# The order of two groups of gathers in one step of a retrieval layer

## The edit

Within a step Pool issues the up rows of the step four before in front of the down rows of the step. The last step keeps the old order. All buffers, waits and the other engines' programs are the same.

```diff
-            for n in range(NSTEP):
-                gather_down(n)
+            for n in range(NSTEP - 1):
                 for m in at_step.get(n, ()):
                     gather_up(m)
+                gather_down(n)
+            gather_down(NSTEP - 1)
+            for m in at_step[NSTEP - 1]:
+                gather_up(m)
```

## The program it belongs to

```
s = jnp.einsum('thsd,hskd->thsk', qv, keys)
sv, si = lax.top_k(s, PEER_TOPK)
...
fv, fi = lax.top_k(cand.reshape(PEER_BLOCK, PEER_HEADS, PEER_TOPK * PEER_TOPK), PEER_TOPK)
eidx = jnp.take_along_axis(cidx.reshape(...), fi, axis=-1)
g = jax.nn.softmax(fv, axis=-1)
u = expert_down[eidx]
act = jax.nn.gelu(jnp.einsum('thkd,td->thk', u, xb).astype(f32), approximate=False) * g
v = expert_up[eidx]
return jnp.einsum('thk,thkd->td', act.astype(v.dtype), v)
```

## Where the time went without the edit

| what | before |
|---|---|
| time, median of 3 (range) | 2133.27 us (2126.73 to 2138.43) |
| the profiled execution: time, span | 2136.03 us, 2134.3 us |
| PE busy | 1262.8 us (59%) |
| DVE busy | 1405.0 us (66%) |
| Pool busy | 1064.3 us (50%) |
| moved by DMA | 696.11 MB, of it 545.33 MB in Pool's queue |
| gathers of down rows (L1880) | 512, 964 ns each on Pool, median 12.0 us to landing |
| gathers of up rows (L1900) | 512, 957 ns each on Pool, median 12.1 us to landing |

### Profiler output for the unedited kernel

The page is one execution under the profiler, slowest core; times in us unless marked ns, Lnnn a source line. Parts: engine busy times, 40 slices in busy tenths (PEclk is TensorE's granted clock), DMA queues, the critical chain, the costliest instruction groups (busy, mean ns, idle before and its releaser), DMA issues.

```text
span 2134.3 us, 20935 instructions
## 1 busy us (share of the span) xinstructions
PE 1262.8 (59%) x6676; PEld 749.9 (35%) x6676; DVE 1405.0 (66%) x3357; ACT 432.9 (20%) x920; POOL 1064.3 (50%) x1103
## 2 busy tenths in 40 slices
PE   5987799766757788767546748852323432323234
PEld 2855566653546555434324415520000100000000
DVE  3679992373477765567876677558675777677630
ACT  4111432440223221233310012211010110110000
POOL 1012221000144665567666566567757677777764
PEclk9899889878878899888769878976666656656657
DMA  9155455627397999999999999999989999999987
GB/s 296 53 164 192 140 183 173 196 81 242 124 339 291 396 402 397 395 404 398 402 406 393 400 378 397 398 393 409 410 322 410 381 409 410 410 409 409 407 342 284
DMA packets 260328, 696.11 MB, mean 326 GB/s; under 512 B 23743, under 2 KB 109847, under 8 KB 259119
## 3 DMA queue, kind: packets, MB, share of 16 engines
q0 software_dynamic: 149760, 545.33, 64.9%
q1 hardware_dynamic: 109346, 148.91, 20.9%
q10 hardware_dynamic: 1112, 0.53, 0.1%
HBM read 685.74 MB, written 9.08 MB: 326 GB/s over the span
## 4 chain that ended last, share of the span: by engine, by line
DMA 23%; POOL 17%; issue 10%; DVE 10%; PE 10%; DVEq 1%; ACT 1%; POOLq 0%; SPq 0%; ACTq 0%
DMA arena<-in_expert_up_dram,rows 16%; POOL arena L1880 9%; POOL arena L1900 8%; DMA arena<-in_expert_down_dram,expert 6%; DVE arena L2558 4%; PE ps L2219 4%; PE ps L2251 3%; DMA arena<-in_w_in_dram 1%; PE ps L2227 1%; DVE arena L2605 1%; PE ps L2430 1%; DMA arena<-in_expert_down_dram,sample 1%; DVEq L2499 1%; DVE arena L2506 0%; DMA arena<-in_expert_up_dram,sample 0%
## 5 line engine op out<-in xcount | busy, mean ns | idle before, releaser
L2558 DVE CUSTOM_DVE_ANT_0 arena<-arena,ps 128x1024 f32<-128x1024 f32 x512 | 613.0, 1219 | 281.1 <-DMA arena<-in_expert_down_dram,expert 270.5
L2219 PE MATMUL ps<-arena 128*32 128x512 f32 x2048 | 370.5, 858 | 629.0 <-DMA arena<-in_expert_up_dram,rows 629.0
L1900 POOL DMA_INDIRECT arena<-in_expert_up_dram,rows x512 | 489.9, 957 | 311.6 <-issue 150.8
L1880 POOL DMA_INDIRECT arena<-in_expert_down_dram,expert x512 | 493.4, 964 | 230.2 <-issue 144.4
L2219 PEld LDWEIGHTS ps<-arena 128*32 128x32 f32 x2048 | 75.7, 137 | 856.7 <-issue 856.5
L2251 PE MATMUL ps<-arena 128*128 128x264 f32 (+1 forms) x1344 | 332.0, 407 | 40.5 <-ACT arena L1959 28.6
L2251 PEld LDWEIGHTS ps<-arena 128*128 128x128 f32 x1344 | 267.4, 203 | 113.2 <-ACT arena L1959 30.3
L719 PE MATMUL ps<-arena 128*128 128x256 f32 (+1 forms) x640 | 160.2, 407 | 3.5 <-ACT arena L548 3.5
L466 POOL TENSOR_TENSOR arena<-arena 128x512 f32<-128x512 f32 x16 | 23.1, 1444 | 242.6 <-DVE arena L1063 242.6
L719 PEld LDWEIGHTS ps<-arena 128*128 128x128 f32 x640 | 125.8, 201 | 46.2 <-issue 26.0
L1920 ACT ACTIVATE arena<-arena 128x8 f32<-128x8 f32 x65 | 13.5, 208 | 583.6 <-DVE arena L2558 583.5
(11 more groups left out here) (461 smaller groups left out, 1803.2 us busy)
## 6 DMA issues: line engine op xcount, KB each, us to landing
arena<-in_w_in_dram SPq DMA_DIRECT2D x42, 1024.0 KB, 16.7
arena<-in_w_ada_dram SPq DMA_DIRECT2D x32, 512.0 KB, 5.9
arena<-in_w_query_dram SPq DMA_DIRECT2D x16, 1024.0 KB, 17.9
arena<-in_w_ada_dram SPq DMA_DIRECT2D x8, 1024.0 KB, 19.3
arena<-in_w_ada_final_dram SPq DMA_DIRECT2D x16, 512.0 KB, 5.0
arena<-in_w_out_dram SPq DMA_DIRECT2D x8, 1024.0 KB, 19.6
arena<-in_expert_down_dram,expert POOLq DMA_INDIRECT x512, 12.0
arena<-in_expert_up_dram,rows POOLq DMA_INDIRECT x512, 12.1
```

Of the source, the lines that this page charges most:

```text
L1880: G.indirect_dma_start(U[i], None, down, bass.IndirectOffsetOnAxis(ap=at, axis=0))\
L1900: G.indirect_dma_start(Vr[r][j], None, up, bass.IndirectOffsetOnAxis(ap=at, axis=0))\
L2219: last = mm(ps[32 * j:32 * j + 32, c, :], Z[:, j, m, :], Vr[r][4 * half + j][:, c * 512:(c + 1) * 512], start=(p % 4 == 0 and m == 0), sto ...
L2558: V.tensor_tensor_reduce(U[i], U[i], row, 1.0, 0.0, ALU.mult, ALU.add, dots[n % 2][:, j:j + 1]).then_inc(s_uused, 1)
```

## Timing with the edit

The edit cost 7.8% of the run time.

With the up rows in front the kernel takes 2301.46 us (median of 8 runs, 2295.05 to 2306.08), against 2134.3 us for the kernel before beside it (8 runs). The ratio is 1.0783, with a 95% interval from 1.0762 to 1.0805: slower by 167 us. The profiled execution after the change has a span of 2297.9 us.

A forecast was written before the change was run, and what follows sets the result against it. The prediction took transfers to bound the kernel from about 700 us on. It summed 2133 us, 0 for the late stretch and 5 for the early one to 2138 us, 8 times in 10 between 2122 and 2178 us.

The forecast's parts named there:

- The transfers bound the kernel: From about 700 us on, the kernel is bound by its transfers, at a DMA share of 1.03.
- The change fills none of Pool's waits: In Pool's queue: down and up groups alternate in either order, so only the lag shortens, by one group of eight gathers.
- The late stretch, after the token-mixer work, stays as it is: Late stretch: indices and weights are ready before the up groups that need them, so the change costs 0 us.
- The early stretch loses 5 us: Early stretch, token-mixer work beside gathers: DVE gets rows later, transfers in flight cover most; 5 us of DMA time lost.
- The strongest way to a slower end: Pool's 34 early waits for PE each grow by 3 us, half reaching the transfers: 50 us, giving 2183 us.

## Looking back

### Why the prediction was wrong

The forecast was no change, 2138 us within 2122 to 2178 us; the measured time is 2301 us, slower by 167 us. The main cause is a ring of waits in the stretch where token-mixer work runs beside the gathers. Pool issues in order, so a step's down rows now stand behind up rows that wait for PE. PE reaches the multiplication that frees those buffers only behind early work that waits for ACT, ACT stands behind the gelu of a step, and the gelu needs the products of the down rows that Pool issued last. While the ring closes, the transfers run dry: in Pool's longest wait, 22.3 us, the DMA share was 1.04 for the first 9 us and 0.10 for the other 14. Over the same gathers the rate was 332 GB/s in place of 395 GB/s, 943 in place of 789 us. Two runs show that it is this. With PE's multiplications moved ahead of the early work of their step, and the up rows still in front, the kernel took 2161 us. With the old order kept until that work is over, and the new one after it, it took 2162 us.

Point by point:

- *The transfers bound the kernel.* Right for the kernel before, whose early stretch ran at a DMA share of 1.02. The step from there to a small cost of moved gathers failed. A full queue here was a state that the order of issue upheld: Pool stood still for longer than the transfers in flight lasted, and the share of the stretch fell to 0.88.
- *The change fills none of Pool's waits, since there still is exactly one up group between two down groups; it is a lag shorter by one group.* Right once the steps run: the one wait for a selection beside the step of the samples was 13.0 us before and 11.7 us after. At the start the first up group did go out in a wait of Pool's (10.9 us before). And whether the up rows' weights are ready was asked for the late stretch alone: in the early one the second up group waited 19.3 us for PE's first multiplication, which needs the first weights. That wait is 14.5 us with the multiplications moved ahead, where the ring is gone, and the early stretch is then only 16 us longer than before the change; it is the smaller part of the loss.
- *The late stretch, after the token-mixer work, stays as it is, as indices and weights are ready in time.* Right for an ordinary step, where the gathers go on 1.25 us apart. It left out the start of a block. There PE waits for DVE to read the sums of the block before, and Pool now waits 18.5 and 17.2 us. The late stretch is 11 us longer, or about 21 us if one allows for one up group fewer (10 us) between the down groups at its ends.
- *The early stretch loses 5 us, since the transfers in flight cover the waits.* This is the step that failed. The mechanism was named: PE's early work is tied to DVE's steps, and the next down group stands behind Pool's wait. The 5 us were put down without a working, with the waits before the change, 3.7 us each, as if they would stay. But those had been short because PE needed, to free the second half of the buffers, the products of a step whose down rows were already followed in the queue by another step's. With the new order PE needs the products of the step that was issued last, and the wait can become the whole way of a step, as the longest one did: rows land, eight products, gelu, softmax, an eviction, early products, a multiplication. The trace shows 8.6 us a wait, up to 22.3 us, and the stretch longer by 154 us, some 139 of them by the ring, as an estimate: that much of the stretch came back (805 in place of 943 us) with the multiplications moved ahead.
- *The strongest way to a slower end: 34 waits each longer by 3 us, half of it lost, 2183 us.* The right mechanism with the wrong size in both factors. Pool's waits for PE grew by 4.9 us each in place of 3, from 125.9 to 299.8 us or by 174 us, and the stretch grew by 154 us, not by half of the waits.

Which half of the up rows does the harm is shown as well. With only the first four rows in front and the other four behind the down rows, the kernel took 2162 us; the first halves waited about as long as with the full change (110 and 102 us over 32 steps), the second halves 52 in place of 195 us. So nearly all of the cost comes with the wait for the multiplication that PE does behind all four pieces of a step's early work.

Nor is it better in general to have PE multiply first. With the old order on Pool that took 2195 us, 60 us more than the kernel before: by the waits, PE then stands before up rows with the early work behind them, and DVE waits for that work. Of the four pairs of a place of the multiplications and an order of the gathers, two fit: down rows in front with the multiplications spread (2135 us), and up rows in front with the multiplications first (2161 us).

That each engine goes through a program of its own and meets the others only at semaphores is what the Trainium skill says in "Trainium Architecture — The Big Picture", section "Inside one NeuronCore"; the trace agrees, with three waits that overlap and end one after the other: ACT's for DVE (16.28 us) at 1437.1, PE's for ACT (19.05 us) at 1444.8, Pool's for PE (22.29 us) at 1453.9 us.

Not tried was to let ACT do its early pieces ahead of the gelu, which might cut the ring at another place.

### What to carry to other kernels

Before moving an item forward in an in-order queue, follow its wait backwards through the program order of every engine until it ends or comes back to the queue; if it comes back, count how many items the queue still holds between the two places, because that, and not the wait's length in the old trace, is its slack. A wait that is short in the trace may be short only because of what was issued before it. A full DMA in the old profile covers such a wait only as long as the transfers that are already issued last, here some 9 of 22 us.

### What was not expected

- The cost is far from even over a group: moving all eight up rows costs 167 us, moving the first four alone 26 us (2161.72 against 2135.44 us).
- The same edit of PE's program costs 60 us with one order of the gathers and gives back 140 us with the other.
- A landing time that falls can be a bad sign: down rows landed in 9.0 us (median) after the change and 12.0 us before, while the kernel became slower. That fewer transfers then shared the DMA engines is an inference from the share, 0.88 in place of 1.02.
